# Sample rows in pairs of column halves, and row tiles scaled on GpSimd

### Which function is being tuned?

```
h  = rmsnorm(x, norm1_g) * (1 + sc1) + sh1           # x * rsqrt(mean(x*x) + eps), then gain and shift
z  = h @ w_in                                        # q, k, v, g, a, cb, cc, ch, ga, gb
o  = gla(q, k, v, decay(a), S0)                      # linear attention with a carried state
o  = norm(o) * silu(g)
m  = sigmoid(ga) * (o @ w_gla_out) + sigmoid(gb) * ((cb * conv(cc * ch)) @ w_conv_out)
x  = x + g1 * (m @ w_o)
h  = rmsnorm(x, norm2_g) * (1 + sc2) + sh2
x  = x + g2 * ((silu(gt) * up) @ w_ffn_out)          # gt, up = split(h @ w_ffn_in)
y  = rmsnorm(x, norm_f_g)
```

### What does the change do?

`scale` of blocks 0 and 1 stays on VectorE; from block 2 on (25 tiles, 24 of 128 rows and one of 64) it is a step of GpSimd's program, between the issues of weight loads. For the sample tile, the matmuls of both halves of the output columns are issued alternately: half 0 with the 64 columns of TensorE's array that write PSUM partitions 0 to 63 of its bank, half 1 with those that write partitions 64 to 127 of its own bank. One semaphore count at the end releases both banks, and the readers of half 1 read from partition 64 on. All of this touches g, v, the projection and the second FFN matmul.

```diff
+def half_row(t, hf):
+    return 64 * hf if t == NPT else 0
...
+            def sample_rows(bs, parts):
+                for i, (lhsT, rhs) in enumerate(parts):
+                    for hf, b in enumerate(bs):
+                        ins = mm(psf(b)[64 * hf:64 * hf + 64, :], lhsT, rhs(hf), i == 0, i == len(parts) - 1)
+                return ins
...
-            def g_(b, t_, wg, t, hf):
+            def g_(b, t_, wg, t, hf, bs):
                 c0, R = tile_cols(t)
+                if bs:
+                    if hf == 0:
+                        for b in bs:
+                            for ev in b.prev:
+                                q.wait_ge(*at(ev))
+                        sample_rows(bs, [(hT[:, k, c0:c0 + R], lambda hf, k=k: wrow(wg[k], hf * 512, 512)) for k in range(KT)]).then_inc(
+                            *pe_full.sig(bs[0].full, bs[1].full, *[w.free for w in wg]))
+                    return
...
+            def f2(b, us, part, t, hf, bs):
...
+                        for j in range(11):
+                            q.wait_ge(*at(("act", part, j, TGRP[t])))
+                        sample_rows(bs, [(actT[:, j, c0:c0 + R], lambda hf, j=j: wrow(us[j], hf * 512, 512)) for j in range(11)]).then_inc(
+                            *pe_full.sig(bs[0].full, bs[1].full, *[u.free for u in us]))
...
-                act(tmpB[0:R, t_.i, :], psf(b)[0:R, :], AF.Silu).then_inc(*act_done.sig(b.free, t_.full))
+                act(tmpB[0:R, t_.i, :], psf(b)[p0:p0 + R, :], AF.Silu).then_inc(*act_done.sig(b.free, t_.full))
...
             def scale(i, j, x, xo, R, ss, last):
+                if i >= 2:
+                    return
...
+            def scale(i, j, x, xo, R, ss, last):
+                if i < 2:
+                    return
+                q.wait_ge(*at(x.full))
+                q.wait_ge(*at(ss.full))
+                eng.tensor_scalar(out=xnP[xo.i][0:R, :], in0=x_tile(x)[0:R, :], scalar1=rstd[0:R, ss.i * 4 + j:ss.i * 4 + j + 1],
+                                  scalar2=None, op0=ALU.mult).then_inc(*pool_done.sig(x.free, xo.full, *([ss.free] if last else [])))
```

More of the change, by code:

```diff
@@ L315, in g_gen @@
         for t in range(17):
+            bs = [bank(), bank()] if t == NPT else None
             for hf in range(2):
-                b = bank()
-                step("g", b, tmp.take(), wg, t, hf)
+                b = bs[hf] if bs else bank()
+                step("g", b, tmp.take(), wg, t, hf, bs)
                 yield
@@ L339, in gla @@
                 st[a]["vt"] = vtr.take()
[L340 to L343, removed]
+                bs = [mbank(), mbank()] if a == NPT else None
+                for hf in range(2):
+                    step("gla_V", bs[hf] if bs else mbank(), st[a]["vt"], wv, a, hf, bs)
+                    yield
             if b is not None:
@@ L445, in ffn2 @@
         for t in range(17):
+            bs = [bank(), bank()] if t == NPT else None
             for hf in range(2):
-                step("f2", bank(), us, part, t, hf)
+                step("f2", bs[hf] if bs else bank(), us, part, t, hf, bs)
                 if part == 1 and hf == 0 and t > 0:
@@ L947, in g_ @@
                     ins = mm(psf(b)[0:R, :], hT[:, k, c0:c0 + R], wrow(wg[k], hf * 512, 512), k == 0, k == KT - 1)
-                ins.then_inc(*pe_full.sig(b.full, *([w.free for w in wg] if (t, hf) == (16, 1) else [])))
+                ins.then_inc(*pe_full.sig(b.full))
             def gla_A(bA, bB, sm, t):
@@ L962, in gla_A, with gla_V @@
                 ins.then_inc(*pe_full.sig(bB.full))
-            def gla_V(b, vt, wv, t, hf):
+            def gla_V(b, vt, wv, t, hf, bs):
                 c0, R = tile_cols(t)
+                if bs:
+                    if hf == 0:
+                        for b in bs:
+                            for ev in b.prev:
+                                q.wait_ge(*at(ev))
+                        sample_rows(bs, [(hT[:, k, c0:c0 + R], lambda hf, k=k: wrow(wv[k], hf * 512, 512)) for k in range(KT)]).then_inc(
+                            *pe_full.sig(bs[0].full, bs[1].full))
+                    return
                 for ev in b.prev:
@@ L1059, in proj @@
                 c0, R = tile_cols(t)
+                if t == NPT:
+                    for b in bs:
+                        for ev in b.prev:
+                            q.wait_ge(*at(ev))
+                    for k in range(KT):
+                        q.wait_ge(*at(("mT", k, TGRP[t])))
+                    sample_rows(bs, [(mT[:, k, c0:c0 + R], lambda hf, k=k: wrow(wo[k], hf * 512, 512)) for k in range(KT)]).then_inc(
+                        *pe_full.sig(bs[0].full, bs[1].full, *[w.free for w in wo]))
+                    return
                 for hf, b in enumerate(bs):
@@ L1066, in proj @@
                         ins = mm(psf(b)[0:R, :], mT[:, k, c0:c0 + R], wrow(wo[k], hf * 512, 512), k == 0, k == KT - 1)
-                    ins.then_inc(*pe_full.sig(b.full, *([w.free for w in wo] if (t, hf) == (16, 1) else [])))
+                    ins.then_inc(*pe_full.sig(b.full))
             def n2_t(bs, xn, t):
@@ L1091, in f1 @@
                     ins.then_inc(*pe_full.sig(b.full, *([w.free] if g == NG - 1 else []), *([("f1_done", part)] if b is bu and (j, g) == (10, 4) else [])))
-            def f2(b, us, part, t, hf):
+            def f2(b, us, part, t, hf, bs):
                 c0, R = tile_cols(t)
+                if bs:
+                    if hf == 0:
+                        for b in bs:
+                            for ev in b.prev:
+                                q.wait_ge(*at(ev))
+                        for j in range(11):
+                            q.wait_ge(*at(("act", part, j, TGRP[t])))
+                        sample_rows(bs, [(actT[:, j, c0:c0 + R], lambda hf, j=j: wrow(us[j], hf * 512, 512)) for j in range(11)]).then_inc(
+                            *pe_full.sig(bs[0].full, bs[1].full, *[u.free for u in us]))
+                    return
                 for ev in b.prev:
@@ L1100, in f2 @@
                     ins = mm(psf(b)[0:R, :], actT[:, j, c0:c0 + R], wrow(us[j], hf * 512, 512), j == 0, j == 10)
-                ins.then_inc(*pe_full.sig(b.full, *([u.free for u in us] if (t, hf) == (16, 1) else [])))
+                ins.then_inc(*pe_full.sig(b.full))
             do = dict(mod_fm=mod_fm, mod_rows=mod_rows, mod_flip=mod_flip, norm_t=norm_t, fold_a=fold_a, fold_h=fold_h, pg_a=pg_a, pg_h=pg_h,
@@ L1210, in s0_load, with g_ @@
                     ins.then_inc(*act_done.sig(("s0_scaled", s)))
-            def g_(b, t_, wg, t, hf):
-                R = tile_cols(t)[1]
+            def g_(b, t_, wg, t, hf, bs):
+                R, p0 = tile_cols(t)[1], half_row(t, hf)
                 q.wait_ge(*at(b.full))
@@ L1222, in gla_A, with gla_V @@
                 act(kdtm[sm.i][0:R, :], psb(bB)[0:R, 0:512], AF.Copy).then_inc(*act_done.sig(bB.free, ("kdtm_g", t)))
-            def gla_V(b, vt, wv, t, hf):
-                R = tile_cols(t)[1]
+            def gla_V(b, vt, wv, t, hf, bs):
+                R, p0 = tile_cols(t)[1], half_row(t, hf)
                 q.wait_ge(*at(b.full))
-                act(vtm[vt.i][0:R, hf * 512:(hf + 1) * 512], psf(b)[0:R, :], AF.Copy).then_inc(*act_done.sig(b.free, ("vtm", t, hf)))
+                act(vtm[vt.i][0:R, hf * 512:(hf + 1) * 512], psf(b)[p0:p0 + R, :], AF.Copy).then_inc(*act_done.sig(b.free, ("vtm", t, hf)))
             def gla_N(o, so, t, hs):
@@ L1672, in proj @@
                         q.wait_ge(*at(("gB_part", 0, s_, hf)))
-                    tt(tmpA[hf][0:R, :], psf(b)[0:R, :], gB1[0:R, ty, hf * 512:(hf + 1) * 512], ALU.mult).then_inc(*dve_done.sig(b.free, ("pa", t, hf)))
+                    tt(tmpA[hf][0:R, :], psf(b)[half_row(t, hf):half_row(t, hf) + R, :], gB1[0:R, ty, hf * 512:(hf + 1) * 512], ALU.mult).then_inc(*dve_done.sig(b.free, ("pa", t, hf)))
                     q.wait_ge(*at(("xres", t)))
@@ L1707, in f2 @@
                     q.wait_ge(*at(("gB_part", 1, s_, hf)))
-                tt(tmpA[hf][0:R, 0:512], psf(b)[0:R, :], gB2[0:R, ty, hf * 512:(hf + 1) * 512], ALU.mult).then_inc(*dve_done.sig(b.free, ("fa", part, t, hf)))
+                tt(tmpA[hf][0:R, 0:512], psf(b)[half_row(t, hf):half_row(t, hf) + R, :], gB2[0:R, ty, hf * 512:(hf + 1) * 512], ALU.mult).then_inc(*dve_done.sig(b.free, ("fa", part, t, hf)))
                 q.wait_ge(*at(("fa", part, t, hf)))
@@ L1731, in pool_program @@
             q = Queue(eng)
+            pool_done = sig("pool_done")
             issued = []
@@ L1749, in waload @@
                 load(walpha[:], w_alpha[:, :], "walpha_landed", ("walpha",))
-            do = dict(wload=wload, waload=waload)
+            do = dict(wload=wload, waload=waload, scale=scale)
             for kind, args in plan:
```

### What did one profiled run look like?

One profiled execution on the slowest core, in us unless ns is written; L12 is line 12 of the kernel. 1 busy time (PEld: TensorE's weight loads), 2 busy tenths in 40 slices (PEclk: granted clock), 3 DMA queues, 4 the chain that ended last, 5 costly groups with the idle time before them and its releaser, 6 DMA issues.

```text
span 1351.8 us, 21608 instructions; the slowest of 8 cores (1343.9 to 1351.8 us)
## 1 busy us (share of the span) xinstructions
PE 1276.9 (94%) x7456; PEld 677.6 (50%) x7456; DVE 669.5 (50%) x1234; ACT 489.3 (36%) x1086; POOL 112.2 (8%) x212
## 2 busy tenths in 40 slices
PE   0589999999999999999999999999999999999997
PEld 0345455445555555555555454455554445555443
DVE  1688676445666667533333249722224542122587
ACT  1587384334555555311111129911110001111233
POOL 2001001010000000101211100100000011000000
PEclk9789999999999999999999999999999999999999
DMA  9947413043222223624685555322231025223122
GB/s 202 213 125 182 69 16 74 6 47 76 40 48 40 48 40 48 110 40 65 91 150 84 83 112 197 63 40 39 32 45 19 0 35 86 45 32 40 64 116 102
DMA packets 62178, 100.22 MB, mean 74 GB/s; under 512 B 22812, under 2 KB 26012, under 8 KB 62072
## 3 DMA queue, kind: packets, MB, share of 16 engines
q0 software_dynamic: 29952, 54.21, 27.1%
q1 hardware_dynamic: 32120, 44.62, 11.1%
HBM read 138.41 MB, written 10.27 MB: 110 GB/s over the span
## 4 chain that ended last, share of the span: by engine, by line
PE 79%; DVE 7%; DMA 6%; issue 4%; ACT 3%; DVEq 0%; SPq 0%; ACTq 0%; POOLq 0%
PE psum L765 77%; DMA sb_wring<-wfm 4%; DVE sb_arena L1356 3%; PE psum L768 2%; ACT sb_arena L1118 1%; DMA sb_arena<-xm 1%; DVE sb_arena L1474 1%; ACT sb_tmpB L1118 1%; DVE sb_arena L1364 1%; DVE sb_arena L1360 1%; ACT sb_rstd L1118 1%; DMA sb_wring<-w_mod 0%; DVE sb_arena L1361 0%; DVE sb_tmpB L1360 0%; DVE sb_wring L1356 0%
## 5 line engine op out<-in xcount | busy, mean ns | idle before, releaser
L765 PE MATMUL psum<-sb_arena,sb_wring 128*128 128x384 bf16 (+4 forms) x4480 | 820.3, 342 | 9.6 <-ACT sb_arena L1118 6.2
L765 PEld LDWEIGHTS psum<-sb_arena,sb_wring 128*128 128x128 bf16 x4480 | 432.4, 98 | 376.8 <-issue 22.8
L1118 ACT ACTIVATE sb_tmpB<-psum 128x384 f32<-128x384 f32 (+1 forms) x264 | 140.4, 533 | 583.9 <-PE psum L765 557.4
L765 PE MATMUL psum<-sb_wring,sb_arena 128*128 128x512 bf16 (+2 forms) x1596 | 349.6, 377 | 1.0 <-DVE sb_arena L1367 1.0
L1356 DVE TENSOR_TENSOR sb_arena<-psum,sb_tmpB 128x384 bf16<-128x384 f32 (+5 forms) x238 | 136.2, 580 | 295.0 <-PE psum L765 284.8
L765 PEld LDWEIGHTS psum<-sb_wring,sb_arena 128*128 128x128 bf16 (+1 forms) x1596 | 155.7, 99 | 179.3 <-issue 5.3
L1738 POOL DMA_DIRECT2D sb_wring<-wfm x128 | 69.9, 554 | 761.4 <-PE psum L765 564.5
L1356 DVE TENSOR_TENSOR sb_tmpB<-psum,sb_tmpB 128x384 f32<-128x384 f32 (+2 forms) x80 | 47.8, 598 | 160.1 <-PE psum L765 160.1
L1118 ACT ACTIVATE sb_arena<-sb_arena 128x1024 bf16<-128x1024 f32 (+3 forms) x64 | 68.0, 1064 | 71.4 <-DVE sb_arena L1356 61.6
L1118 ACT ACTIVATE sb_arena<-psum 128x256 bf16<-128x256 f32 (+5 forms) x143 | 69.0, 496 | 67.8 <-PE psum L765 44.8
L1356 DVE TENSOR_TENSOR sb_arena<-psum,sb_arena 128x512 f32<-128x512 f32 (+1 forms) x104 | 71.4, 687 | 35.5 <-PE psum L765 35.3
(11 more groups left out here) (98 smaller groups left out, 528.6 us busy)
## 6 DMA issues: line engine op xcount, KB each, us to landing
sb_wring<-wfm POOLq DMA_DIRECT2D x128, 256.0 KB, 7.9
sb_arena<-xm SPq DMA_DIRECT2D x29, 512.0 KB, 11.8
sb_arena<-xp SPq DMA_DIRECT2D x16, 512.0 KB, 12.5
sb_wring<-w_mod POOLq DMA_DIRECT2D x32, 256.0 KB, 7.6
ym<-sb_arena SPq DMA_DIRECT2D x16, 512.0 KB, 2.6
sb_wring<-w_ffn_out POOLq DMA_DIRECT2D x22, 256.0 KB, 4.2
sb_wring<-w_in POOLq DMA_DIRECT2D x16, 256.0 KB, 11.9
sb_wring<-w_o POOLq DMA_DIRECT2D x8, 256.0 KB, 9.7
```

The lines of the kernel that those rows point to most:

```text
L765: return eng.matmul(out, lhsT=lhsT, rhs=rhs, start=start, stop=stop)
L1118: return eng.activation(out=out, in_=in_, func=func, **kw)
```

### How fast was the old version?

| | before |
|---|---|
| time, median of 3 runs | 1355.15 us |
| time of the profiled execution | 1353.37 us |
| span of its slowest core | 1351.8 us |
| TensorE busy | 1276.9 us (94%) |
| VectorE busy | 669.5 us (50%) |
| ScalarE busy | 489.3 us (36%) |
| GpSimd busy | 112.2 us (8%), all of it issues of loads |

### What was predicted before the run?

The prediction took TensorE to bound the sample tile and VectorE, with ScalarE close behind, the scaling stretch. From 1355.2 us it took 9.5 for the pairs and 2.5 for the scaling: 1343.2 us, between 1337 and 1351.

### What happened to the run time?

The edit cost 0.89% of the run time.

The kernel after takes 1367.31 us (median of 4, 1365.27 to 1368.69) against 1355.4 us before: ratio 1.0089, 95% interval 1.0074 to 1.0104. It became about 12 us slower; 1343 us had been forecast. (A run in which the cores of one die showed a lower clock throughout is left out of every ratio here.)

What follows compares the result with a forecast made beforehand.

Steps and rivals of the forecast that it cites:

- The pairs halve the sample tile's matmuls: Sample tile, 92 matmuls of 64 columns: two column halves run at once, 20.8 us becoming 9.8 to 11.5 us.
- That this TensorE time is time at the end: Sample tile: its stages keep TensorE full, so its saving shortens the kernel, about 9.5 us after a little for later eviction.
- Up to 3.4 us a tile is hidden: Scaling on GpSimd: a block of four tiles takes about 14 us, so up to 3.4 us a tile costs nothing.
- The 1 to 3 us that the prediction allowed for the first block: First block scaled on GpSimd, where TensorE already waits tile by tile: may lose 1 to 3 us.
- The price itself: GpSimd's time to scale one tile: the prediction found it in no row of the profile.
- That relief of VectorE brings 2.5 us: 90 to 120 us: moving sixteen scalings (11.0 us) off VectorE gains 2.5 us, at most about 6, with ScalarE next.
- The way to the other side: Scaling of 25 tiles: GpSimd at some 5 us a tile adds 40 us, ending near 1385 us; chance of slower 0.07.
- The share named for VectorE slowed by shared memory access: Scaling on GpSimd: sharing memory access could slow VectorE as much as GpSimd taking some 5 us a tile.

### Why was the prediction wrong?

The main cause of the measured slowdown is the scaling of the own rows' 17 tiles on GpSimd. "The pairs" are the sample tile's matmuls issued as alternating column halves. With the pairs kept and GpSimd scaling only those tiles, the kernel took 1367.3 us (ratio 1.0094), the same as the whole change (1367.3, 1.0089); with the pairs kept and no scaling on GpSimd, the ratio was 0.9977. In the stretch of these blocks the kernel after needed 63.5 us for 337 matmuls that took 47.2 before: 10.5 us more idle time, with GpSimd's scaled tiles as what ended all 11.4 us of the idle time there, and 5.8 us of longer matmuls, at a mean granted clock of 0.89 in place of 1.00.

**The pairs halve the sample tile's matmuls: right.** From the rate of the matmuls with 32 columns, 9.3 to 11 us less TensorE time was forecast; 92 matmuls went from 20.8 to 10.9 us. By the Trainium skill, TensorEngine Tiling (Array Packing), Key Properties, tiles of the array can load weights and multiply independently; the trace agrees, at 0.118 us a matmul in place of 0.226.

**That this TensorE time is time at the end: mis-sized.** 9.5 us were counted; the pairs alone gave a ratio of 0.9977, about 3 us. The prediction said that these stages keep TensorE full and took off only "a little" for the later eviction. In the projection stage the next transpose then waited 1.5 us for VectorE; at the end of the kernel both halves of the last tile are evicted after the last matmul, and the way from the last matmul to the last store grew from 5.5 to 8.0 us. These account for 4 us; some 2 more are not accounted for (TensorE's saving in that run was 8.9 us).

**"Up to 3.4 us a tile is hidden": the step that failed.** GpSimd's price was unknown, and the room for it was set by dividing a block's 14 us by its four tiles. The price turned out to be 2.84 us for most tiles, under that bound, and the kernel still slowed. The bound was wrong in two ways. It was read in the prefix (the blocks ahead of the core's own rows), where it holds: with only its blocks 2 and 3 on GpSimd the kernel stayed as fast as without (ratio 0.9976). In the own rows the three-tile blocks come faster: VectorE began their scalings 7.1 us apart before (112.8, 119.9, 127.0 us), 2.4 us a tile. And a block's length is how much work an engine may do per block, not how late the result may come. What counts is the time from the reciprocal norms to the transposes. For one block of the own rows it was about 4.3 us before (117.7 to 122.0 us), which VectorE's 2.08 us for three tiles fit; GpSimd took 8.5 us. Over the five blocks of the own rows this room was 8.9, 5.5, 4.3, 8.6 and 9.5 us, GpSimd took 11.5, 8.5, 8.5, 8.5 and 11.3 us, and TensorE waited 2.5, 3.4, 3.6, 0 and 1.9 us. GpSimd's rate alone, as an estimate, explains little: 17 tiles x 2.84 = 48.3 us, where the kernel before had 45.9 us from the first of these blocks' norms to the last one's transposes (96.0 to 142.0 us). With only every second tile on GpSimd, no wait of TensorE for it was left and the loss was gone (ratio 0.9981). The 1 to 3 us that the prediction allowed for the first block stood in no term of its sum; with blocks 2 and 3 alone on GpSimd, TensorE waited for none of its tiles.

**The price itself.** By the Trainium skill, GPSIMD Engine Reference, section 3.1, GpSimd's best case is about 1.8 cycles an element at 1.2 GHz, an estimate of 1024 x 1.8 / 1.2 = 1.5 us for a tile; the trace has 2.84 us, 3.3 cycles an element, and the measurement decides.

**That relief of VectorE brings 2.5 us: not seen.** The term was read from the wrong stretch: the prediction put sixteen scalings and 3.4 us of TensorE's waits for them between 90 and 120 us, but its rows span 60 to 120 us. Only seven of the sixteen lie wholly behind 90 us, and all 3.4 us of waits lie before 78 us, at the prefix's block 2. VectorE's busy time from 90 to 120 us fell by 5.6 us in the full change and TensorE's did not rise. With only blocks 2 and 3 on GpSimd the ratio was 0.9976, with none 0.9977: moving that work was worth nothing measurable. With these two blocks moved the 3.4 us of waits were gone, but TensorE's waits for two other kinds of VectorE's work went from 1.0 and 1.2 us to 2.9 and 2.9 us. That the stretching of VectorE's work by GpSimd caused this fits the order of the work, but no run separates the two. ScalarE was 28.7 of 30 us busy from 90 to 120 us and may have held that stage; that is argued, not shown.

**The way to the other side: right in kind, wrong in condition.** The prediction named a slow GpSimd and put it at 5 us a tile and 40 us in all. The slow side came already at 2.84 us, and with 12 us net. The share named for VectorE slowed by shared memory access was real but small: its scans went from 1.27 to 1.45 us, some 2.3 us in all, three small copies from 0.16 to 0.65 us each, and blocks 2 and 3 alone, with that slowing in them, lost nothing against the pairs alone; it may have cost what the relief was worth. By the Trainium skill, GPSIMD Engine Reference, Specifications, GpSimd shares its SBUF interfaces with VectorE and contends with instructions that run in a 2-port perf mode or have two SBUF inputs. For two SBUF inputs the trace agrees: the scans grew, and the operation with an input in PSUM stayed at 0.75 us. No run here shows in which mode the copies, with one input, ran.

### What carries over to other kernels?

Before work goes to a slower idle engine, measure the time between its input being ready and its first reader arriving, in every stage that the change reaches. A rate that fits the length of a stage says nothing of a result that a loop waits for: 8.5 us did not fit into 4.3 us, though GpSimd was busy for only 14% of the whole kernel. Where half of the work fits, half may be moved, but only if the engine relieved is what the stage waits for; here it brought nothing.

Before a wait is counted as a gain, check that it lies in the stretch for which it is counted: here rows of 60 to 120 us had been put down to 90 to 120 us.

When two matmul groups are merged into a pair, both results come at the end of it. In the last tile of a kernel that puts an eviction behind the last matmul that used to be hidden.

### What was not expected of the hardware?

GpSimd's multiplication of a 128x1024 f32 tile by a scalar per partition, with bf16 output, took 2.84 us as a median and 3.85 us at the longest, and the one tile with 64 rows took 2.84 us as well (means in the run with only the own rows' tiles on GpSimd: 2.85 and 2.84). Against VectorE's 0.75 us that is a factor of 3.8.

In the kernel after TensorE worked 0.69 us between 132 and 136 us and otherwise waited for GpSimd; between 136 and 140 us its granted clock was 0.50, the lower level, and eight matmuls of 512 columns took the time of sixteen. Of the 16.3 us lost in the stretch, 5.8 are matmuls that ran longer, so the waits alone understate a stall's price by about a third.
